# First feed-forward block by seven products, three modulation pieces multiplied on TensorE

**Profiler page.** The page is one execution under the profiler, slowest core; times in us unless marked ns, Lnnn a source line. Parts: engine busy times, 40 slices in busy tenths (PEclk is TensorE's granted clock), DMA queues, the critical chain, the costliest instruction groups (busy, mean ns, idle before and its releaser), DMA issues. The chain is left out here.

```text
span 2483.0 us, 38913 instructions
## 1 busy us (share of the span) xinstructions
PE 2419.5 (97%) x14856; PEld 2227.7 (90%) x14856; DVE 1773.0 (71%) x2701; ACT 907.4 (37%) x1740; POOL 351.1 (14%) x373
## 2 busy tenths in 40 slices
PE   6999999999999899999999999999999999999998
PEld 4998999789889789979988997899899979989997
DVE  4887588867454869887856988786567559866864
ACT  4211121343344554424435442343421154423432
POOL 0000000110121521202202220121200022201211
PEclk9999999999999999999999999999999999999999
DMA  7544455444222323263342326333344323243333
GB/s 246 163 141 136 124 152 165 132 120 145 67 57 73 93 98 94 64 221 98 86 143 96 86 70 211 102 86 107 98 145 137 106 84 100 69 146 101 86 107 114
DMA packets 359638, 289.76 MB, mean 117 GB/s; under 512 B 38918, under 2 KB 317334, under 8 KB 358454
## 3 DMA queue, kind: packets, MB, share of 16 engines
q1 hardware_dynamic: 359478, 287.59, 38.3%
HBM read 275.32 MB, written 12.18 MB: 116 GB/s over the span
## 5 line engine op out<-in xcount | busy, mean ns | idle before, releaser
L2064 DVE TENSOR_TENSOR w_lo<-w_raw,w_hi 128x512 fp32r<-128x512 f32 (+2 forms) x287 | 260.8, 912 | 281.0 <-ACT w_hi L1458 278.0
L1458 ACT ACTIVATE w_hi<-w_raw 128x512 fp32r<-128x512 f32 (+2 forms) x287 | 228.6, 799 | 602.5 <-DMA w_raw<-in_ffn_w_dram 231.4
L969 PE MATMUL psum<-w_hi,act_hi 128*128 128x512 f32 x800 | 319.1, 399 | 4.8 <-DVE w_lo L2064 4.8
L971 PE MATMUL psum<-w_hi,act_lo 128*128 128x512 f32 x800 | 317.1, 396 | 0.0
L970 PE MATMUL psum<-w_lo,act_hi 128*128 128x512 f32 x800 | 317.0, 396 | 0.0
L1044 PE MATMUL psum<-hT_hi,w_hi 128*128 128x320 f32 x1216 | 278.0, 310 | 0.6 <-DVE w_lo L2064 0.4
L1044 PE MATMUL psum<-hT_lo,w_hi 128*128 128x320 f32 x1216 | 277.1, 309 | 0.0
L1044 PE MATMUL psum<-hT_hi,w_lo 128*128 128x320 f32 x1216 | 277.0, 309 | 0.0
L1088 PE MATMUL psum<-hT_hi,w_hi 128*128 128x320 f32 x684 | 211.6, 309 | 1.6 <-DVE z_quarters L2348 1.6
L1090 PE MATMUL psum<-hT_hi,w_lo 128*128 128x320 f32 x684 | 211.4, 309 | 0.0
L1089 PE MATMUL psum<-hT_lo,w_hi 128*128 128x320 f32 x684 | 211.3, 309 | 0.0
(11 more groups left out here) (301 smaller groups left out, 5316.6 us busy)
## 6 DMA issues: line engine op xcount, KB each, us to landing
w_raw<-in_ffn_w_dram SPq DMA_DIRECT2D x116, 512.0 KB, 4.4
w_raw<-in_ffn_w_dram SPq DMA_DIRECT2D x148, 256.0 KB, 2.9
w_raw_next<-in_ffn_w_dram SPq DMA_DIRECT2D x60, 512.0 KB, 5.4
ada_raw<-in_ada_w_dram SPq DMA_DIRECT2D x56, 512.0 KB, 3.6
ada_tile_ffn<-in_ada_w_dram SPq DMA_DIRECT2D x40, 512.0 KB, 4.1
w_raw<-in_ab_w_in_dram SPq DMA_DIRECT2D x28, 512.0 KB, 4.1
w_raw<-in_sc_w_in_dram SPq DMA_DIRECT2D x24, 512.0 KB, 4.0
ada_first<-in_ada_w_dram SPq DMA_DIRECT2D x4, 2048.0 KB, 19.0
```

Of the source, the lines that this page charges most:

```text
L969: mm(out, a_hi, b_hi, start=first, stop=False)
L971: return mm(out, a_lo, b_hi, start=False, stop=final)
L1458: A(dst, src, ACT.Copy).then_inc(w_hi_ok, 1)
L2064: V.tensor_tensor(d_, a, b.bitcast(F32), ALU.subtract).then_inc(w_lo_ok, 1)
```

**Timings so far.**

| | before |
|---|---|
| time, median of 3 | 2480.43 us (2480.0 to 2482.57) |
| span of the profiled execution | 2483.0 us |
| TensorE (PE) busy | 2419.5 us, 97%, 14856 instructions |
| VectorE (DVE) busy | 1773.0 us, 71% |
| ScalarE (ACT) busy | 907.4 us, 37% |
| GpSimd (POOL) busy | 351.1 us, 14% |
| DMA | 289.76 MB, mean 117 GB/s |
| granted TensorE clock, mean | 0.994 |

**Computes.**

```python
def modulation(cond, w, b):                      # w: 1024 x 9216, one per layer
    m = jax.nn.silu(cond) @ w + b
    return m.reshape(cond.shape[0], 1, N_MOD, D_MODEL)
def modulate_in(x, g_pre, mod, j):
    return rmsnorm(x, g_pre) * (1.0 + mod[:, :, 3 * j + 1]) + mod[:, :, 3 * j]
def gated_residual(x, out, g_post, mod, j, weight):
    return x + weight * mod[:, :, 3 * j + 2] * rmsnorm(out, g_post)
def swiglu(h, w13, w2):
    a, g = jnp.split(h @ w13, 2, axis=-1)
    return (jax.nn.silu(g) * a) @ w2
```

**Modification.** Sublayer 0 gets the form of sublayers 2, 3 and 5: three plain tiles and 19 tiles by seven products. The 28 jobs of 256 columns go away. The seven pieces that they made are made as follows: the piece for the gate of sublayer 0 (`GATE0`) by 32 matmuls on TensorE between the plain units of sublayer 0 (`direct_gate`, two bursts of 16), and the others by the schedule of pieces `MODS`, which moves the later pieces on as well. The second output stretch of sublayers 0, 2 and 3 (kind "rest") makes one piece each with 32 matmuls on TensorE in bursts of 12, 12 and 8 (`direct_rest`); the convolution sublayer 4 makes three pieces on VectorE in place of two. The tiles of a "rest" piece lie where rows 2 to 4 of x lie, which are read back afterwards; in sublayer 0 x is read back from the inputs.

```diff
-PLAIN = {2: (3, 0), 3: (3, 0), 5: (3, 0)}
+PLAIN = {0: (3, 0), 2: (3, 0), 3: (3, 0), 5: (3, 0)}
...
-JOBS = {0: (0, 2 * D, (HF, HF), (3, 3))}
-assert (sum(JOBS[0][2]) + sum(JOBS[0][3])) * JW == NMOD - 2 * D
-MODS = {1: [[(1, 0), (1, D)]], 2: [[(1, 2 * D), (1, 3 * D)], []], 3: [[(1, 4 * D), (1, 5 * D)], []],
-        4: [[(1, 6 * D), (1, 7 * D)]], 5: [[(1, 8 * D)], []]}
-assert sorted(z for q in MODS.values() for y in q for z in y) == [(1, j * D) for j in range(9)]
+GATE0 = (0, 2 * D)
+MODS = {0: [[(0, 3 * D), (0, 4 * D)], [(0, 5 * D)]], 1: [[(0, 6 * D), (0, 7 * D)]], 2: [[(0, 8 * D), (1, 0)], [(1, D)]],
+        3: [[(1, 2 * D), (1, 3 * D)], [(1, 4 * D)]], 4: [[(1, 5 * D), (1, 6 * D), (1, 7 * D)]], 5: [[(1, 8 * D)], []]}
+assert sorted([GATE0] + [z for q in MODS.values() for y in q for z in y]) == [(0, j * D) for j in range(2, 9)] + [(1, j * D) for j in range(9)]
 MW, MODC = 256, 1024
-STEPS = {"ffn": [1 + j for j in range(16)], "ab": [2, 2, 3, 3, 4, 4, 5, 5, 7, 9, 10, 10, 11, 11, 12, 12], "sc": [2 + j for j in range(16)]}
-SUMS_AT = {"ffn": (10, 18), "ab": (6, 12), "sc": (11, 19)}
-ROWS_AT = {"ffn": (13, 21), "ab": (7, 99), "sc": (13, 21)}
-STORE_AT = {"ffn": (15, 99), "ab": (9, 15), "sc": (15, 23)}
-LOADS = {"ffn": [3, 3, 3] + [4 + j for j in range(13)], "ab": [4, 4, 5, 5, 5, 6, 6, 7, 7, 8, 8, 10, 12, 13, 13, 13],
-         "sc": [2, 2, 2] + [4 + j for j in range(13)]}
-LATE = (3, 0)
+STEPS = {"ffn": [1 + j for j in range(16)], "rest": [99] * 8,
+         "ab": [2, 2, 3, 3, 4, 4, 5, 5, 7, 9, 10, 10, 11, 11, 12, 12], "sc": [2 + j for j in range(16)] + [18, 18, 19, 19, 20, 20, 21, 22]}
+SUMS_AT = {"ffn": (10, 18), "rest": (99,), "ab": (6, 12), "sc": (11, 19, 99)}
+ROWS_AT = {"ffn": (13, 21), "rest": (13,), "ab": (7, 99), "sc": (13, 21, 99)}
+STORE_AT = {"ffn": (15, 99), "rest": (14,), "ab": (9, 15), "sc": (15, 23, 99)}
+LOADS = {"ffn": [3, 3, 3] + [4 + j for j in range(13)], "rest": [3, 3, 3, 7, 7, 7, 9, 9],
+         "ab": [4, 4, 5, 5, 5, 6, 6, 7, 7, 8, 8, 10, 12, 13, 13, 13], "sc": [2, 2, 2] + [4 + j for j in range(13)] + [17, 17, 18, 18, 19, 19, 20, 21]}
+SC_LAST = (4, 6, 8)
+REST_AT = {5: (0, 1, 2), 8: (3, 4, 5), 10: (6, 7)}
+DIRECT_LOADS = {2: (0, 1), 3: (2, 3), 4: (4, 5), 5: (6, 7)}
+DIRECT_AT = {3: (0, 1, 2, 3), 5: (4, 5, 6, 7)}
...
+            def load_direct(k):
+                if k >= 4:
+                    sp.wait_ge(direct_used, k - 3)
+                else:
+                    sp.wait_ge(xT_ok, NT)
+                layer, col = GATE0
+                src = ada_w[layer].rearrange("(p k) n -> p k n", k=KD)[:, k, col:col + MODC]
+                dma(direct[k % 4][:], src).then_inc(direct_loaded[k % 4], 16)
...
+            def direct_gate(n):
+
+                for k in DIRECT_AT.get(n, ()):
+                    pe.wait_ge(direct_loaded[k % 4], 16 * (k // 4 + 1))
+                    for i in range(4):
+                        last = mm(PS[32 * i:32 * i + 2, DIRECT_BANK, 0:MW], csil[:, :, k], direct[k % 4][:, i * MW:(i + 1) * MW], start=(k == 0), stop=(k == KD - 1))
+                    last.then_inc(mod_mm if k == KD - 1 else direct_used, 1)
+
+            def direct_rest(ph, u):
+
+                for k in REST_AT.get(u, ()):
+                    slot, count = TILE(AG(ph, k))
+                    pe.wait_ge(ada_landed[slot], count)
+                    if k == 0:
+                        pe.wait_ge(q_summed, U_CROSS(ph["g1"] - 1))
+                    for i in range(4):
+                        last = mm(PS[32 * i:32 * i + 2, SUM_BANK["rest"][0], 0:MW], csil[:, :, k], ada_tile["rest"][slot][:, i * MW:(i + 1) * MW], start=(k == 0), stop=(k == KD - 1))
+                        if i == 2:
+                            last.then_inc(ada_used, 1)
+                    last.then_inc(ada_used, 1)
+                    if k == KD - 1:
+                        pe.wait_ge(ada_used, USED(AG(ph, k)))
+                        pe.sem_inc(mod_mm, 1)
...
                     if s in PLAIN:
                         for i in range(1, ph["plain"]):
-                            in_unit(ph, 0, i, 2)
-                            in_unit(ph, 1, i, 2)
+                            for r in range(2):
+                                in_unit(ph, r, i, 2)
+                                direct_gate(ph["nin"] + 2 * i + r)
                         for g in range(ph["g0"], ph["g1"]):
                             pair_products(s, ph, g)
-                        out_phase(s, ph, ACT_HI, ACT_LO)
-                    elif kind == "ffn":
-                        if z:
-                            for r in range(2):
-
-                                pe.wait_ge(out_evac, ph["oe"] - NT + (3 if (ph["nin"] + r) % 2 else 1))
-                                in_unit(ph, r, 0, 2)
-                        with pe.Fori(1, HF) as i:
-                            in_unit(ph, 0, i, 2)
-                            in_unit(ph, 1, i, 2)
                         out_phase(s, ph, ACT_HI, ACT_LO)
...
-            def job_half(ph, q, h, i=0, turn=True):
-
-                j = ph["jb"] + q
-                dve.wait_ge(ada_loaded[h], (i + (j + 1)) * 16)
-                if h == 1:
-                    own.wait_back(0)
-                for k in range(KD // 2):
-                    for cd in range(2):
-                        if k:
-                            own.wait_back(1)
-                        col = csil[:, cd, h * (KD // 2) + k:h * (KD // 2) + k + 1]
-                        w = ada[:, h, k, :]
-                        if h == 0 and k == 0:
-                            ins = V.tensor_scalar(acc[:, cd, :], w, col, None, ALU.mult)
-                        else:
-                            ins = V.scalar_tensor_tensor(acc[:, cd, :], w, col, acc[:, cd, :], ALU.mult, ALU.add)
-                        own.mark(ins)
-                own.wait_back(0)
-                dve.sem_inc(ada_used[h], 1)
-                if h == 1 and turn:
-                    job_turn(ph, q, i)
-
-            def job_turn(ph, q, i=0):
-                j = ph["jb"] + q
-                need(dve, red_ok, i + j)
-                own.link(V.transpose(accT[:].rearrange("p a b -> p (a b)"), acc[:].rearrange("p a b -> p (a b)")))
...
-            def modulation_rows(ph, z):
-
-                b = ph["mb"] + z
+            def modulation_rows(b, kind, bank):
+
                 dve.wait_ge(mod_mm, MM(b))
                 dve.wait_ge(bias_in, BIAS(b))
-                dve.wait_ge(mod_stored, STORED(b - 1))
+                need(dve, mod_stored, STORED(b - 1))
                 for i in range(4):
                     rows = slice(32 * i, 32 * i + 2)
-                    V.tensor_tensor(mod_rows[ph["kind"]][rows, :], PS[rows, SUM_BANK[ph["kind"]][z], 0:MW], mod_bias[rows, :], ALU.add).then_inc(mrow_ok, 1)
+                    V.tensor_tensor(mod_rows[kind][rows, :], PS[rows, bank, 0:MW], mod_bias[kind][rows, :], ALU.add).then_inc(mrow_ok, 1)
 
             def add_step(ph, j):
-                g, k, kind = 8 * ph["mb"] + j, j % 8, ph["kind"]
+                g, k, z, kind = AG(ph, j), j % 8, j // 8, ph["kind"]
                 slot, count = TILE(g)
                 dve.wait_ge(ada_landed[slot], count)
                 if kind == "ab" and j == 8:
-                    dve.wait_ge(mod_mm, MM(g // 8 - 1))
+                    dve.wait_ge(mod_mm, MM(ph["mb"]))
                 if k:
-                    dve.wait_ge(ada_used[0], USED(g - 1))
+                    dve.wait_ge(ada_used, USED(g - 1))
                 for cd in range(2):
-                    w, col, acc = ada_tile[kind][slot][:], csil[:, cd, k:k + 1], mod_acc[kind][j // 8][cd][:]
+                    w, col, acc = ada_tile[kind][slot][:], csil[:, cd, k:k + 1], mod_acc[kind][z][cd][:]
                     if k == 0:
-                        V.tensor_scalar(acc, w, col, None, ALU.mult).then_inc(ada_used[0], 1)
+                        V.tensor_scalar(acc, w, col, None, ALU.mult).then_inc(ada_used, 1)
                     else:
-                        V.scalar_tensor_tensor(acc, w, col, acc, ALU.mult, ALU.add).then_inc(ada_used[0], 1)
+                        V.scalar_tensor_tensor(acc, w, col, acc, ALU.mult, ALU.add).then_inc(ada_used, 1)
...
+                        for t in range(2):
+                            load_out(s, ffn_w2[l, f], c0, ph, 4 + 2 * t, 6 + 2 * t)
+                            reload_x(s, t)
+                        load_out(s, ffn_w2[l, f], c0, ph, 8)
+                        sp.wait_ge(ada_used, USED(AG(ph, 8 * len(ph["mods"]) - 1)))
+                        for t in range(2, NT):
+                            reload_x(s, t)
+                        sp.wait_ge(mod_stored, STORED(ph["mods_end"] - 1))
+                        load_cols(s + 1)
```

More of the change, by code:

```diff
@@ L236, in build @@
         j0 = arena + 2 * HF * TOK * 4
[L237 to L241, removed]
+        held_at = j0 + 13184
         held_hi, held_lo, held_raw = [], [], []
@@ L284, in build @@
         ab_acc = arena + 20 * TOK * 4 + 10240
```

(166 more changed lines are left out.)

138 lines of the change are left out of this document (34 added, 104 removed).

**After the run.** New time over old: 1.0129, so slower.

The kernel takes 2513.18 us (median of 4 runs, 2511.34 to 2519.6) against 2481.5 us before on the same occasions (2480.0 to 2483.48). The ratio is 1.0129, with a 95% interval of 1.0115 to 1.0142: 1.3% slower.

What follows compares the result with a forecast made beforehand. The prediction took TensorE to bound the kernel: 33.4 us of matmuls removed less 19.7 us added (16.6 direct pieces, 3.1 closing sums) makes 13.7 us less. It forecast 2466.5 us, between 2459 and 2477.

Steps and rivals of the forecast that it cites:

- TensorE as the bound: Whole kernel: TensorE's row stands at 97% of the span; in the first block busy 446.3 of 448.5 us, VectorE 356.8.
- 33.4 us of matmuls removed: First feed-forward block: 19 pairs of units go to seven products, 228 matmuls of 320 columns fewer at 0.1466 us each.
- 16.6 us for direct pieces: Four pieces of 1024 columns go to TensorE, 32 small matmuls each: at most 4.2 us a piece, added.
- The three more closing sums: Closing sums, one per piece made on VectorE, rise from 9 to 12: 3.1 us added.
- I expect no new stall over 2 us: VectorE had 95 us free in the seven-product block, so no new stall, apart from the convolution block's 8 more accumulation steps.
- The convolution block: Its 8 more accumulation steps were excepted from the no-stall claim, without a size; closing sums were priced one per VectorE piece.
- The strongest way to slower: TensorE stands still 2 us or more at eleven bursts, product sums 1 us late at 19 pairs: over 40 us; slower 0.06.
- The second way: By the seven-product block's 415.8 us: first block 426.6, 21.9 less; other blocks give back 8.3 + 1.0; 12.6 us less.

**Why the forecast of a faster kernel was wrong.**

The main cause: in the second output stretches of three feed-forward blocks the tiles for the bursts have three buffers, so the fourth and the seventh tile's load must wait until a burst on TensorE has read the buffers. This wait sits in the one in-order issuing queue that also carries the next weights of TensorE itself. The weights leave late, land behind 1 to 2 MB of other transfers, and TensorE stands still: over the kernel it waits 37.4 us for split weights, where it was 5.2 before. With six buffers, the same bursts and the same bytes, the kernel took 2484.2 us in place of 2513.2, level with the kernel before (ratio 1.0004, 0.9994 to 1.0013). Late issue and bytes together cost more than the two apart. With the waits kept and the tiles cut to 8 KB it took 2499.9 us; with neither waits nor loads for tiles 3 to 7, all bursts kept, 2480.9 us.

The Trainium skill, page "DMA: Bandwidth & Descriptors", section "Anatomy of one DMA — SWDGE (gpsimd) path", says that "DMA engines do not wait on semaphores": a wait happens on the issuing sequencer before dispatch. The section is on transfers issued by GpSimd; here SyncE issues them. The traces agree for this queue: in one such stretch it waited for bursts 16.8 us, once for 11.1 us without issuing anything, and 0.8 us with six buffers.

Point by point:

- TensorE as the bound: right, and it is what made late weights costly.
- 33.4 us of matmuls removed: right. The second input stretch of the first block, 11 tiles of 12 matmuls fewer, fell from 154.9 to 135.5 us, 19.4 us, and 11 x 12 x 0.1466 is 19.35. In the first input stretch 14.1 us less and 3.7 us for the gate's bursts should have made -10.4; it was -5.6. The trace shows the same kind of wait there. The gate's tiles have four buffers, so the fifth tile's load waited 15.5 us for the first burst, until 72.47 us. A weight load went out behind it at 73.35 and reached ScalarE at 80.83; TensorE stood still 2.3 us, and the granted clock was 0.51 between 82.9 and 86.3 us, its lower level. With what matmuls lose at half the clock over that stretch, some 4 of the 4.8 us missing are explained, an estimate from one trace; no run took this wait away. The rows are the queue's wait (SPq; total, times, the longest), its issues and TensorE behind the stall.

```profile
SPq L585 <- PE psum L1039: 16.0, 2, 15.5
...
56.43 0.55 SPq L585 DMA_DIRECT2D w_raw<-in_ffn_w_dram  x1
72.47 0.83 SPq L585 DMA_DIRECT2D ada_direct<-in_ada_w_dram  x2
73.35 1.39 SPq L585 DMA_DIRECT2D w_raw<-in_ffn_w_dram  x1
...
83.20 0.90 PE L983 MATMUL psum<-hT_hi,w_hi 128*128 128x320 f32 x2 [2.26 <-DVE w_lo L1966]
```

- 16.6 us for direct pieces: right. From one matmul's start to the next, the bursts of the three second output stretches take 13.0 us, those of the gate 3.7 us. The three more closing sums, priced at 3.1 us, were right too: a sum takes 0.97 us from its first matmul to the next start where nothing is waited for behind it, so 2.9 us.
- "I expect no new stall over 2 us": this step failed. It put new stalls at nothing; TensorE's waits for split weights rose by 32.2 us, from 5.2 to 37.4. The step compared VectorE's free time and never asked what the loads of the tiles wait for, and what stands behind them in the queue. Sublayer 2's second output stretch had stalls of 8.1 us on late weights, the longest 5.7. Of its growth of 14.6 us, 4.3 are bursts, 7.3 more waiting for weights than before, and about 3 the rest, with matmuls at the lower clock behind the stalls among it.
- The convolution block: its third piece was priced at the closing sum of 1.0 us alone, and that sum runs in the next stretch; the input stretch grew by 8.5. TensorE's waits for split weights there rose from none to 7.6 us. Without that piece's loads, all its steps kept, 5.6 came back. Its loads wait in the same queue for VectorE's steps; how much is the wait and how much the 4 MB is open. Of the 3 us left, 2.0 are waits for weights and 1 is unexplained.
- The strongest way to slower, 2507 us, came near the 2513 us by luck: it had the eleven bursts themselves waiting 2 us or more each, and the sums for the seven products coming late by 1 us at 19 pairs. The nine bursts of the output stretches were preceded by 3.3 us of idle time in all, and the second input stretch of the first block, with 11 of the 19 pairs, took the 135.5 us that the same stretch takes in the other blocks. What stood still was the queue that waited for the bursts.
- The second way, by the length of a block with seven products, put the first block at 426.6 us. It took 440.1: its second output stretch alone lost 14.4 us where 4.2 was priced.
- With both large queue effects taken away, the gain is still smaller than forecast: six buffers and no loads of the convolution block's third piece gave 2477.8 us, ratio 0.9986, some 3.4 us faster than before, where 13.7 was forecast. The rest is made of small terms. In the trace with six buffers the three output stretches are still 4.2, 6.2 and 7.6 us longer than before, where 4.2 was priced for each, and the first input stretch misses about 3 us. The convolution block's input stretch is 3 us longer even without those loads, where nothing was priced.

**What to carry to other kernels.**

When work moves to the engine that bounds the kernel, draw the waits of its input tiles in the order in which the transfer queue meets them: a load that waits for a step of that engine holds back every load behind it, the engine's own operands too. Give such tiles enough buffers that the queue meets only waits that are long fulfilled, or put the loads where the releasing step already lies behind (this second way was not run here). Idle time of another engine said nothing on this.

**What the runs showed of the hardware.**

Small matmuls with a two-column weight, written in turn to four groups of 32 partitions, cost far less than their durations. 32 records of 256 columns of 0.38 us each took 1.91 us together (start, duration); whether the four groups are what makes it cheap was not tested:

```profile
71.80 1.91 PE L1039 MATMUL psum<-ada_direct,cond_silu 128*2 128x256 f32 x32
```

A stall of TensorE can cost more than itself. After the stall of 5.67 us in sublayer 2's second output stretch, matmuls of 512 columns started every 0.43 us for some 4 us, against 0.235 us before it: the granted clock had fallen from its upper to its lower level, 2.4 to 1.2 GHz. Behind an earlier stall of 1.46 us in that stretch they started every 0.235 us. The view of busy time by stretch has the granted clock as PEclk, before the long stall, behind it, and then again:

```profile
core 0: us, PE busy (x) PEld busy (x) DVE busy (x) ACT busy (x) POOL busy (x), PEclk, DMA share, GB/s
1295.00:1301.90 6.90, 6.90 (x47) 4.41 (x45) 0.00 (x0) 0.00 (x0) 0.00 (x0) 1.00 0.50 163
1307.60:1311.60 4.00, 4.00 (x9) 3.13 (x10) 2.33 (x4) 2.99 (x6) 0.00 (x0) 0.50 0.37 110
1311.60:1318.00 6.40, 5.93 (x38) 4.06 (x37) 6.05 (x12) 2.44 (x5) 0.00 (x0) 1.00 0.21 69
```

The Trainium skill, page "TensorE: Matmul & The Clock Gate", section "What's actually happening", names these two levels, and the trace agrees: the granted clock is 0.50 of full speed behind the stall, and 0.427 / 0.235 us a start is 1.8.
